# The state-space build moves from the first feed-forward into the mixing stage, and the first feed-forward's up products become block products

## The chip, the core and the metric

The kernel runs on one NeuronCore of one Trainium2 chip, in float32 throughout. The metric is the device time of one execution in microseconds (us). The engines are named as in the profile: PE (TensorE's matmuls) and PEld (its weight loads), DVE (VectorE), ACT (ScalarE), POOL (GpSimd) and SP (SyncE, which here issues the DMAs).

## The reference

The reference runs one hybrid block and then two further layers on 512 tokens of width 1024. Three parts of it matter here. The first is the mixing at the end of `token_mixer`: two branches (hyena and RWKV) are projected, gated and added.

```python
g_hy, g_rw = jnp.split(jax.nn.sigmoid(gate_cols), 2, axis=-1)
mixed = (g_hy * y_hy + g_rw * (y_rw @ p['rw_proj'])) @ p['w_out']
```

The second is the feed-forward that follows each of the two later mixers (sparse attention, and a diagonal state-space layer called S5). It has 22 tiles of 128 value channels and 22 of gate channels.

```python
up = h @ w_up                                        # 1024 -> 2 * 2816
up = causal depthwise convolution(up, 3 taps) + conv_b
val, gate = jnp.split(up, 2, axis=-1)
return (jax.nn.silu(gate) * val) @ w_down
```

The third is the S5 layer. Its matrices (powers of the transition, scaled input and output matrices, and the direct responses over 8 steps) depend on the weights alone and on no token:

```python
ab_re, ab_im = decay * jnp.cos(a_im * dt), decay * jnp.sin(a_im * dt)
bb_re, bb_im = coef * b                              # complex
x = associative_scan(ab * x + bb * u);  y = c_re * x_re - c_im * x_im + d * u
```

## The kernel before

Work is cut into stages. Each stage is one block with one instruction list per engine and semaphores between them, and it ends in a barrier of all engines (L84 to L91), so a stage starts when the slowest engine of the one before, SP included, is done. A weight ring (L118) of 3 slots of 2 MB is filled by SP: `load_ahead` (L144) issues each chunk's load as soon as the counter `used` says that the chunk 3 places earlier has been used up, and it blocks SP until then.

`Chain` (L106) makes an engine wait for its own last instruction. The order of work on each engine is the order written in its function; nothing is planned by a program.

**The mixing stage** (`mix_branches`, L1701) loops over 8 output tiles `i`. For each, PE makes 2 gate products of 8 matmuls (L1722) and 2 projections of 4 matmuls (L1729), all 128x128 by 128x512; ACT takes the sigmoid of the gates (L1742); DVE multiplies and adds (L1750, L1751). Tiles alternate between PSUM banks 0 to 3 and 4 to 7. SP only loads weights. In the trace a float32 matmul is two instructions. The stage is followed by `to_residual` (L1840), whose first product needs only weights that have landed.

**The first feed-forward** (`conv_ffn` with layer 0 and `side` set, L2736) makes its 22 pairs of up tiles plainly: 16 matmuls of 512 columns a pair (L2846; the first pair is made in the stage before). ACT copies with scale and bias (L2986), DVE adds the two other taps (L3139), ACT takes the silu, DVE multiplies (L3040). The down products (L2901) are block products: Winograd's form of Strassen's scheme, 7 products in place of 8, with sums of blocks made on DVE (`sums`, L3042).

**The second feed-forward** (layer 1, `side` None) makes only its first 2 pairs plainly. The other 20 are units `(j, c)` of 256 channels: 7 products of 4 matmuls of 256 columns (`block_sum`, L2859) in place of 8. DVE makes the sums of weight blocks (`unit_sums`, L3069) and joins the products (`unit`, L3094); ACT and DVE then convolve from SBUF (L2970, L3091).

**The build of the S5 matrices** (`S5Build`, L3232) is threaded through the first feed-forward's up products (L2848 to L2855, L2991 to L2997, L3148 to L3160). SP issues 19 small loads (L3288, L3290). A set-up follows: angles and factors on DVE and ACT, `pe_c` and `pe_cols` on PE, `dve_columns` and `dve_powers` on DVE. Then there are 8 steps. Step `i` is:

- `dve_inputs(i)` (L3493): fractions for the sine table, then the input matrix in `inP`. From step 1 on its first instruction waits until the table store of step `i - 1` has landed (`tab_stored`, L3498; what it then writes is scratch, not the table).
- `pe_turn(i)` (L3379): 8 transposes of `inP`. It waits for `dve_inputs(i)` and for the evacuation of step `i - 1` (`taps_copied`).
- `act_step(i)` (L3348): sines, and copies of the turned matrix.
- `dve_outputs(i)` (L3523): the output matrix `CP`, and the last of the table.
- `pe_taps(i)` (L3389): 32 small matmuls, after `dve_outputs(i)`; `dve_taps(i)` (L3545) evacuates them.
- SP's `sync_store(i)` (L3298): three stores to DRAM, `CP` (512 KB, in the trace `s_c_powers`), the turned matrix (512 KB, `s_work`) and the table (384 KB, `s_b`).

In the feed-forward `dve_outputs(i)` stands in one tile and `dve_inputs(i + 1)` in the next, with a tile's matmuls on PE and its convolution on DVE between them. `sync_blank` (L3292) writes 4 MB of zeros to `s5_taps`, and `sync_taps` (L3311) puts the 8-step responses into it with 64 small DMAs during the down products.

## Time and profile before

| | |
|---|---|
| median of 3 runs | 3606.65 us (3606.26 to 3608.77) |
| the profiled execution's own time | 3609.94 us |
| its span, first to last instruction | 3608.2 us |
| mean granted clock of PE | 0.97 of full |
| PE busy | 3281.7 us, 91% of the span |
| PEld, DVE, ACT, POOL busy | 49%, 40%, 17%, 0% |
| DMA moved | 689.83 MB, mean 191 GB/s |

The page's line of the span in 40 slices of 90 us reads, for PE and DVE:

```profile
PE   6978899898997988899989899989999976999998
DVE  2255666444113000000000135752666674157776
```

Each digit is the busy share of a slice in tenths. The mixing stage lies in slices 10 and 11 (861 to 1032 us), the first feed-forward in slices 28 to 33 (2515 to 2963 us) and the second in the last five (3203 to 3608 us). PE is busy nearly everywhere; DVE is almost idle in the mixing stage and busy in both feed-forwards.

### The profile page before, as it was taken

How to read it: one execution, taken by the hardware profiler on the slowest of the kernel's cores; microseconds unless marked ns; L12 is line 12 of the kernel's file. 1: busy time of each engine (PE TensorE's matmuls, PEld its weight loads, DVE VectorE, ACT ScalarE, POOL GpSimd, SP SyncE). 2: the span in 40 equal slices, each digit the busy share in tenths (PEclk: the TensorE clock that was granted, in tenths of full speed). 3: DMA queues.
4: the chain of work that ended last, by engine and by line, in shares of the span. 5: the costliest groups of instructions: out<-in, count | busy, mean ns of one | idle time of the engine just before them, and what ended most of it. 6: DMA issues, size and time to landing. Idle time of an engine off the chain costs nothing. (4 is left out here: it accounts for less than half of the span.)

```text
span 3608.2 us, 49891 instructions
## 1 busy us (share of the span) xinstructions
PE 3281.7 (91%) x21661; PEld 1750.7 (49%) x21661; DVE 1456.1 (40%) x2603; ACT 619.8 (17%) x1226; POOL 8.0 (0%) x40
## 2 busy tenths in 40 slices
PE   6978899898997988899989899989999976999998
PEld 3557787544444333333333343455444434468853
DVE  2255666444113000000000135752666674157776
ACT  2133332110012000000000122161222003031200
POOL 0000000000000000000000000000000000000000
PEclk9989999899997999999999999999999997999999
DMA  6134444311225999999999921102333564212233
GB/s 245 48 122 146 164 146 148 132 58 35 88 82 240 430 430 430 431 430 427 426 430 426 380 74 47 49 22 63 135 120 129 171 186 187 70 66 75 94 134 128
DMA packets 202974, 689.83 MB, mean 191 GB/s; under 512 B 31240, under 2 KB 96252, under 8 KB 176517
## 3 DMA queue, kind: packets, MB, share of 16 engines
q1 hardware_dynamic: 201768, 686.28, 48.8%
q8 instruction: 171, 2.80, 0.3%
q10 hardware_dynamic: 989, 0.36, 0.0%
q14 instruction: 46, 0.38, 0.0%
HBM read 661.94 MB, written 22.31 MB: 190 GB/s over the span
## 5 line engine op out<-in xcount | busy, mean ns | idle before, releaser
L2073 PE MATMUL banks<-weight_ring,xe_T 128*64 128x512 f32 x1312 | 295.3, 596 | 42.1 <-DMA weight_ring<-in_exp_w 39.9
L2846 PE MATMUL banks<-h_T,weight_ring 128*128 128x512 f32 x704 | 306.5, 594 | 2.1 <-PEq L91 2.1
L2846 PEld LDWEIGHTS banks<-h_T,weight_ring 128*128 128x128 f32 x704 | 132.2, 190 | 163.1 <-issue 163.0
L2073 PEld LDWEIGHTS banks<-weight_ring,xe_T 128*64 128x64 f32 x1312 | 90.3, 137 | 234.4 <-issue 159.4
L2089 PE MATMUL banks<-weight_ring,hid_T 128*64 128x512 f32 x656 | 147.0, 596 | 12.0 <-DMA weight_ring<-in_exp_w 12.0
L2409 PE MATMUL banks<-h_T,weight_ring 128*128 128x512 f32 x320 | 142.1, 597 | 0.0
L2073 PE MATMUL banks<-h_T,xe_T 128*64 128x512 f32 x464 | 105.5, 596 | 17.7 <-DMA h_T<-in_exp_w 17.6
L1722 PE MATMUL banks<-h_T,weight_ring 128*128 128x512 f32 x256 | 112.9, 600 | 3.9 <-PEq L91 3.9
L3774 PE MATMUL banks<-weight_ring,h_T 128*128 128x512 f32 x256 | 113.0, 603 | 2.6 <-PEq L91 2.6
L3139 DVE SCALAR_TENSOR_TENSOR conv<-banks,cols,conv 128x511 f32<-128x511 f32 (+1 forms) x96 | 71.9, 749 | 100.4 <-ACT conv L2986 97.8
L2236 DVE TENSOR_TENSOR hid<-silu,banks 128x1024 f32<-128x1024 f32 x16 | 19.5, 1221 | 222.9 <-issue 179.9
L2174 ACT ACTIVATE expert_out<-banks 64x512 f32<-64x512 f32 x32 | 18.9, 591 | 518.6 <-PE banks L2089 518.4
L2859 PE MATMUL banks<-token_sums,unit_sums 128*128 128x256 f32 x480 | 106.9, 379 | 0.0
L613 PE MATMUL banks<-h_T,weight_ring 128*128 128x512 f32 x224 | 97.8, 592 | 2.8 <-PEq L91 2.8
L2089 PEld LDWEIGHTS banks<-weight_ring,hid_T 128*64 128x64 f32 x656 | 45.2, 137 | 111.9 <-issue 90.8
L2409 PEld LDWEIGHTS banks<-h_T,weight_ring 128*128 128x128 f32 x320 | 59.6, 190 | 78.2 <-issue 76.5
L2859 PEld LDWEIGHTS banks<-token_sums,unit_sums 128*128 128x128 f32 x480 | 91.2, 190 | 12.4
L2241 DVE COPY hid_T<-banks 128x512 f32<-128x512 f32 x32 | 20.6, 686 | 189.3 <-PE banks L2104 189.3
L734 PE MATMUL banks<-h_T,weight_ring 128*128 128x512 f32 x192 | 86.8, 609 | 1.6 <-PEq L91 1.6
L421 PE MATMUL banks<-weight_ring,silu_c 128*32 128x512 f32 x576 | 75.3, 644 | 10.3 <-PEq L91 4.6
L2206 DVE TENSOR_SCALAR xe_T<-banks,mods_interleaved 128x128 f32<-128x128 f32 x32 | 10.9, 405 | 182.6 <-PE banks L2115 182.6
L1196 PEld LDWEIGHTS banks<-x 64*64 64x64 f32 x2304 | 71.2, 135 | 23.4 <-issue 10.1
(665 smaller groups left out, 5231.6 us busy)
## 6 DMA issues: line engine op xcount, KB each, us to landing
weight_ring<-in_exp_w SPq DMA_DIRECT2D x123, 2048.0 KB, 15.7
h_T<-in_exp_w SPq DMA_DIRECT2D x41, 2048.0 KB, 15.7
weight_ring<-in_ada_w SPq DMA_DIRECT2D x24, 2048.0 KB, 8.8
weight_ring<-in_ffn_w_up SPq DMA_DIRECT2D x44, 1024.0 KB, 6.3
weight_ring<-in_ffn_w_down SPq DMA_DIRECT2D x20, 2048.0 KB, 7.7
expert_out<-in_exp_w SPq DMA_DIRECT2D x19, 2048.0 KB, 19.1
weight_ring<-in_mod_w SPq DMA_DIRECT2D x12, 2048.0 KB, 8.6
spare<-in_exp_w SPq DMA_DIRECT2D x9, 2048.0 KB, 20.5
```

Of the source, the lines that this page charges most:

```text
L421: mm = pe.matmul(k.ps[32 * q:32 * q + 32, bank, :], k.silu[:, kt, :], w[:, kt, :], start=kt < 4, stop=kt >= 4)
L613: mm = pe.matmul(k.ps[:, b, :], w[:, kt, m * P:m * P + P], hT[:, kt, 0:L], start=kt == 0, stop=kt == 7)
L734: mm = pe.matmul(k.ps[:, bank(i), :], w[:, kt, m * P:m * P + P], hT[:, kt, 0:L], start=kt == 0, stop=kt == 7)
L1196: mm = pe.matmul(k.ps[half(g), bank, at(j, c)], piece(left, d, g, j, c), piece(right, d, g, j, c), start=True, stop=True)
L1722: mm = pe.matmul(k.ps[:, b + c, :], wg[:, c, kt, m * P:m * P + P], hT[:, kt, 0:L], start=kt == 0, stop=kt == 7)
L2073: mm = pe.matmul(k.ps[64 * half:64 * half + 64, 2 * c + b % 2, :], R.rows[:, e // 2 % 2, kt, (e % 2) * CAP:(e % 2 + 1) * CAP], w[:, r, 512 ...
L2089: mm = pe.matmul(k.ps[64 * o:64 * o + 64, 6 + e % 2, :], hidT[:, 4 * (c % 2) + r, 64 * h:64 * h + 64], w[:, r, 512 * o:512 * o + 512], sta ...
L2409: mm = pe.matmul(out, w[:, kt, m * P:m * P + P], hT[:, kt, :], start=kt == 0, stop=kt == 7)
L2846: mm = pe.matmul(k.ps[:, b + c, :], w[:, c, kt, m * P:m * P + P], hT[:, kt, :], start=kt == 0, stop=kt == 7)
L2859: mm = pe.matmul(k.ps[:, unit_bank[n], low_tokens], left[:, kt, :], right[:, kt, :], start=kt == 0, stop=kt == 3)
L3139: ins = dve.scalar_tensor_tensor(out=y, in0=k.ps[:, bank(i, c), 0:L - d], scalar=tap(i, c, s), in1=y, op0=ALU.mult, op1=ALU.add)
L3774: mm = pe.matmul(k.ps[:, 4 * c + t, :], g[:, kt, t * P:t * P + P], w[:, kt, :], start=kt == 0, stop=kt == 7)
```

## The change

`mix_branches` gets a `side` and works in 24 slots of 8 matmuls: slot `s` is part `s % 3` of tile `s // 3`, where parts 0 and 1 are the two gate products and part 2 is both projections. Gate products alternate between banks 0, 1 and 2, 3, the projections always use banks 4 and 5, and banks 6 and 7 (`pair`) are the build's. The build's steps stand in slots 8 to 23, two slots a step. All engines follow the same slot order.

```diff
-def mix_branches(k, hT, hy, rw, mixed):
+def mix_branches(k, hT, hy, rw, mixed, side):
+    SLOTS_IN, STEPS = 3 * DT, 8
+    step_at = lambda s: (s - STEPS) // 2 if s >= STEPS else None
+    gate_bank = lambda i: 2 * (i % 2)
+    loaded_by = (2, 2, 3, 4, 5, 6, 6, 7)
         @block.sync
         def _(sync):
+            side.sync_start(sync)
+            k.ring.load_ahead(sync, 1)
+            side.sync_blank(sync)
+            for i in range(8):
+                k.ring.load_ahead(sync, loaded_by[i])
+                side.sync_store(sync, i)
             k.ring.load_ahead(sync, 8)
+            side.sync_end(sync)
         @block.tensor
+            for s in range(SLOTS_IN):
...
+                    if i >= 2 and part == 0:
+                        pe.wait_ge(gated, i - 1)
...
+                    if i:
+                        pe.wait_ge(mixed_done, i)
...
+                if s == 2:
+                    side.pe_c(pe, pair)
+                if s == 4:
+                    side.pe_cols(pe, pair)
+                if s >= STEPS and s % 2 == 0:
+                    side.pe_turn(pe, step_at(s), pair)
+                if s >= STEPS and s % 2:
+                    side.pe_taps(pe, step_at(s), pair)
         @block.scalar
...
+                if s == 1:
+                    side.act_exp(act)
+                if s == 2:
+                    side.act_c(act, pair)
+                    side.act_waves(act)
+                if s >= STEPS and s % 2 == 0:
+                    side.act_step(act, step_at(s), pair)
         @block.vector
+            side.dve_blank(dve)
+            for s in range(SLOTS_IN):
+                if part == 2:
+                    dve.wait_ge(gated, i + 1)
+                    dve.wait_ge(products, i + 1)
+                    if i % 2:
+                        dve.sem_inc(k.ring.used, 1)
+                    g = gates[:, i % 2, :, :]
+                    link(dve.tensor_tensor(g, g, k.ps[:, 4:6, :], ALU.mult))
+                    dve.tensor_tensor(mixed[:, i, :], g[:, 0, :], g[:, 1, :], ALU.add).then_inc(mixed_done, 1)
+                if s == 1:
+                    side.dve_angles(dve, side_link)
+                if s == 2:
+                    side.dve_factors(dve, side_link)
+                if s == 4:
+                    side.dve_columns(dve, side_link, pair)
+                    side.dve_powers(dve, side_link)
+                    side.dve_inputs(dve, side_link, 0)
+                if s >= STEPS and s % 2 == 0:
+                    side.dve_outputs(dve, side_link, step_at(s))
+                if s >= STEPS and s % 2:
+                    if step_at(s) + 1 < 8:
+                        side.dve_inputs(dve, side_link, step_at(s) + 1)
+                    side.dve_taps(dve, step_at(s), pair)
```

The first feed-forward loses `side`. It now has 2 plain pairs and 20 units, as the second one has, with banks 0 and 1 for the first pair where the second has 0 and 4 (hence one added wait of unit 0 for `conved`). The 64 small DMAs move into its up products, 8 after each of 8 chunk loads, and now read from a DRAM copy of the responses, which `sync_end` writes at the end of the mixing stage:

```diff
-    units = [] if side else [(j, c) for j in range(1, FF_M) for c in range(2)]
-    plain = FF_T if side else 2
+    units = [(j, c) for j in range(1, FF_M) for c in range(2)]
+    plain = 2
             def _(sync):
+                if steps_follow:
+                    sync.wait_ge(k.s5_blanked, 16 * 4)
                 for j in range(11):
                     k.ring.load_ahead(sync, j + 1)
+                    if steps_follow and 1 <= j < 9:
+                        scatter_taps(k, sync, j - 1)
...
-    conv_ffn(k, k.hT, 0, S5Build(k, ctx))
+    conv_ffn(k, k.hT, 0, True)
...
     def sync_end(self, sync):
+        sync.wait_ge(self.sem["taps_copied"], 16)
+        sync.dma_start(self.k.s5_tap_rows, self.taps[:]).then_inc(self.sem["taps_kept"], 16)
+        sync.wait_ge(self.sem["taps_kept"], 16)
         for name in ("cp_stored", "in_stored", "tab_stored"):
             sync.wait_ge(self.sem[name], 16 * 8)
...
+def scatter_taps(k, sync, part):
+    t4, h = part // 2, part % 2
+    for j in range(STEP):
+        p0, c0 = 32 * t4 + 16 * h, SSM_C * j
+        sync.dma_start(k.s5_taps[c0:c0 + SSM_C, bass.DynSlice(t4, 8, step=4), h, c0:P],
+                       k.s5_tap_rows[p0:p0 + SSM_C, :, 0:P - c0]).then_inc(k.s5_stored, 16)
```

## Rows read from the trace of the kernel before

**Rows 1.** Busy time by stage (`us, busy (x)` per engine, granted clock, DMA share, GB/s).

```profile
861.01:1031.67 170.66, 166.74 (x385) 73.47 (x385) 15.30 (x16) 9.47 (x10) 0.00 (x0) 0.99 0.24 84
2515.40:2820.62 305.22, 304.13 (x1008) 138.75 (x1009) 198.42 (x393) 67.50 (x116) 0.00 (x0) 1.00 0.37 125
3202.67:3458.21 255.54, 255.54 (x1153) 218.95 (x1153) 187.95 (x334) 49.95 (x83) 0.00 (x0) 1.00 0.24 83
```

**Rows 2.** Timeline of PE, the mixing stage (start us, us, engine, line).

```profile
861.01 15.67 PE L1722 MATMUL banks<-h_T,weight_ring 128*128 128x512 f32 x32 [3.91 <-PEq L91]
...
876.51 3.60 PE L1729 MATMUL banks<-hyena_out,weight_ring 128*128 128x512 f32 x8
...
883.38 13.90 PE L1722 MATMUL banks<-h_T,weight_ring 128*128 128x512 f32 x32
...
1031.67 8.80 PE L1840 MATMUL banks<-weight_ring,mixed 128*128 128x512 f32 x16 [3.92 <-PEq L91]
```

**Rows 3.** Timeline of PE, both feed-forwards: first up and down products, last down product.

```profile
2515.40 27.70 PE L2846 MATMUL banks<-h_T,weight_ring 128*128 128x512 f32 x64 [1.04 <-PEq L91]
...
2820.62 7.03 PE L2901 MATMUL banks<-weight_ring,ffn_act 128*128 128x512 f32 x16
...
2957.05 1.02 PE L2901 MATMUL banks<-weight_ring,silu 128*128 128x512 f32 x2
...
3202.67 13.97 PE L2846 MATMUL banks<-h_T,weight_ring 128*128 128x512 f32 x32 [1.05 <-PEq L91]
...
3458.21 7.03 PE L2901 MATMUL banks<-weight_ring,ffn_act 128*128 128x512 f32 x16
...
3595.33 1.02 PE L2901 MATMUL banks<-weight_ring,silu 128*128 128x512 f32 x2
```

**Rows 4.** Timeline of PE, one insertion of the build in the first feed-forward.

```profile
2791.44 1.04 PE L3386 MATMUL banks<-square,s_work 128*128 128x128 f32 x8
2792.31 13.90 PE L2846 MATMUL banks<-h_T,weight_ring 128*128 128x512 f32 x32
```

**Rows 5.** Timeline of DVE: mixing stage, then the build's set-up and one step.

```profile
884.63 1.22 DVE L1750 TENSOR_TENSOR gates<-gates,banks 128x1024 f32<-128x1024 f32 x1 [24.64 <-ACT gates L1742]
...
885.89 0.69 DVE L1751 TENSOR_TENSOR mixed<-gates 128x512 f32<-128x512 f32 x1
...
2563.18 0.42 DVE L3452 COPY s_cols<-banks 128x256 f32<-128x256 f32 x1
...
2575.62 0.29 DVE L3484 TENSOR_TENSOR s_diag<-s_d,s_const 128x128 f32<-128x128 f32 x1
...
2782.40 0.42 DVE L3501 TENSOR_TENSOR s_b<-s_numbers,s_cols 128x256 f32<-128x256 f32 x1
...
2789.79 0.28 DVE L3548 COPY step_taps<-banks 128x112 f32<-128x112 f32 x1
...
2797.06 0.69 DVE L3491 TENSOR_TENSOR s_products_a<-s_powers,s_c 128x512 f32<-128x512 f32 x1
```

**Rows 6.** SP's table store in its last step, and stores with median us to landing.

```profile
2802.89 0.88 SPq L3309 DMA_DIRECT2D s_matrices<-s_b  x1
...
s_matrices<-s_c_powers SPq DMA_DIRECT2D x8, 512.0 KB, 2.8
...
s_matrices<-s_b SPq DMA_DIRECT2D x8, 384.0 KB, 4.2
```

**Rows 7.** DMA issues from 2597 to 2598 us: the first table store.

```profile
s_matrices<-s_b SPq DMA_DIRECT2D x1, 384.0 KB, 6.0
```

**Rows 8.** Busy time by stretch, just after the mixing stage.

```profile
1033.00:1034.00 1.00, 1.00 (x2) 0.37 (x2) 0.00 (x0) 0.12 (x1) 0.00 (x0) 0.50 0.93 377
```

**Rows 9.** DMA issues from 1027 to 1034 us.

```profile
weight_ring<-in_exp_w SPq DMA_DIRECT2D x1, 2048.0 KB, 8.0
```

**Rows 10.** DMA issues from 2820 to 2823 us.

```profile
weight_ring<-in_ffn_w_down SPq DMA_DIRECT2D x1, 2048.0 KB, 7.5
gain_row<-gain_rows SPq DMA_DIRECT2D x1, 512.0 KB, 8.2
```

More of the change, by code:

```diff
@@ L1706, in _ @@
         @block.sync
         def _(sync):
+            side.sync_start(sync)
[4 more added lines that the diff above has]
+                side.sync_store(sync, i)
             k.ring.load_ahead(sync, 8)
+            side.sync_end(sync)
         @block.tensor
         def _(pe):
-            for i in range(DT):
-                j, m, b = i // 2, i % 2, 4 * (i % 2)
-                if m == 0:
-                    k.ring.wait(pe, 2 * j)
+            for s in range(SLOTS_IN):
+                i, part = s // 3, s % 3
+                j, m = i // 2, i % 2
@@ L1716, in _ @@
                 wg = k.ring.chunk(2 * j).rearrange("p (c k n) -> p c k n", c=2, k=8)
                 wp = k.ring.chunk(2 * j + 1)[:, 0:2048].rearrange("p (c k n) -> p c k n", c=2, k=4)
-                if i >= 2:
-                    pe.wait_ge(mixed_done, i - 1)
-                for c in range(2):
+                if part < 2:
+                    if m == 0 and part == 0:
+                        k.ring.wait(pe, 2 * j)
+                    if i >= 2 and part == 0:
+                        pe.wait_ge(gated, i - 1)
@@ L1721, in _ @@
                     for kt in range(8):
-                        mm = pe.matmul(k.ps[:, b + c, :], wg[:, c, kt, m * P:m * P + P], hT[:, kt, 0:L], start=kt == 0, stop=kt == 7)
-                if m:
-                    mm.then_inc(k.ring.used, 1)
-                else:
-                    k.ring.wait(pe, 2 * j + 1)
-                for c, src in ((0, hy), (1, rw)):
-                    for kt in range(4):
-                        mm = pe.matmul(k.ps[:, b + 2 + c, :], wp[:, c, kt, m * P:m * P + P], src[:, kt, :],
-                                       start=kt == 0, stop=kt == 3)
@@ L1731, in _ @@
-                mm.then_inc(products, 1)
+                        mm = pe.matmul(k.ps[:, gate_bank(i) + part, :], wg[:, part, kt, m * P:m * P + P], hT[:, kt, 0:L], start=kt == 0, stop=kt == 7)
+                    if part:
+                        mm.then_inc(gate_products, 1)
+                else:
+                    if m == 0:
+                        k.ring.wait(pe, 2 * j + 1)
+                    if i:
+                        pe.wait_ge(mixed_done, i)
+                    for c, left in ((0, hy), (1, rw)):
+                        for kt in range(4):
+                            mm = pe.matmul(k.ps[:, 4 + c, :], wp[:, c, kt, m * P:m * P + P], left[:, kt, :], start=kt == 0, stop=kt == 3)
+                    mm.then_inc(products, 1)
@@ L1744, in _ @@
         @block.vector
         def _(dve):
[L1746 to L1751 removed]
+            link, side_link = Chain(dve, linked), Chain(dve, side.sem["side_linked"])
+            side.dve_blank(dve)
@@ new lines, in _ @@
+            for s in range(SLOTS_IN):
+                i, part = s // 3, s % 3
+                if part == 2:
+                    dve.wait_ge(gated, i + 1)
+                    dve.wait_ge(products, i + 1)
+                    if i % 2:
+                        dve.sem_inc(k.ring.used, 1)
[16 more added lines that the diff above has]
+                    side.dve_taps(dve, step_at(s), pair)
@@ L2752, in conv_ffn @@
     JOINS = 7
-    last_unit = {b: i for i in range(FF_T) for b in (2 * (i % depth), 2 * (i % depth) + 1)}
     ends = ((1, 2, 3, 4, 5, 6, 7), (1, 2, 6, 7, 4, 5, 3))
@@ L2845, in _ @@
                             for kt in range(8):
[L2846 removed]
+                                mm = pe.matmul(k.ps[:, bank(i, c), :], w[:, c, kt, m * P:m * P + P], hT[:, kt, :], start=kt == 0, stop=kt == 7)
                         mm.then_inc(products, 1)
[L2848 to L2855 removed]
                 def block_sum(u, n, left, right):
@@ L2878, in _ @@
                         pe.wait_ge(joined, JOINS * (u - 1) + 4)
+                    else:
+                        pe.wait_ge(conved, 1)
                     block_sum(u, 5, wsum[:, 0], hsum[:, 0])
```

160 lines of the change are left out of this document (38 added, 122 removed).

## The prediction

> **What bounds the kernel now.** I read the page's slices first, then the busy time by stage, then the timelines of PE, DVE and SP. PE sets the time in all three stretches that the change touches: it is busy 166.7 of 170.7 us in the mixing stage, 304.1 of 305.2 us in the up products of the first feed-forward and all 255.5 us in those of the second [rows 1]. In the mixing stage DVE works 15.3 us, so it seems to have room for the build; with it, the first feed-forward's up products keep DVE busy 198.4 us. Two questions decide: what the block products save, and whether PE still sets the pace of the mixing stage when the build is threaded through 170 us in place of 305.
>
> **What the first feed-forward saves.** After the change its program is that of the second one, with the same tiles, so the second one's own rows price it. From the first up product of the stage to the last down product the first takes 2957.05 - 2515.40 = 441.65 us, the second 3595.33 - 3202.67 = 392.66 us [rows 3]. The difference is 49.0 us. It can be seen in parts: a plain pair is 16 matmuls, two slots of 6.87 us [rows 2], so 13.7 us and 21 of them 288.5 us. Of the 305.2 us the other 16.7 are the build on PE; one insertion of turns costs 2792.31 - 2791.44 = 0.87 us [rows 4]. The up products alone fall from 305.2 to 255.5 us; the down products take 136.4 us in the one and 137.1 us in the other. What moves with it on SP is 64 small DMAs, from the down products to the up products, 8 of them behind each of 8 chunk loads. I cost them at nothing: a chunk lasts PE two units, some 24 us, and is loaded two chunks before it is due, so a block of 8 issues delays a load that has tens of us to spare. If that cover were gone, PE and DVE's block sums would wait for each chunk. The added wait for `conved` in unit 0 stands behind the first plain pair (13.7 us of PE), by when DVE's first convolution is done. I take -49.0 us, with -47 and -50 as ends.
>
> **What the mixing stage pays: PE.** Time runs from its first matmul (861.01). A slot is 883.38 - 876.51 = 6.87 us; the first two take 15.5 us, as the clock falls after the idle time at the stage's start [rows 2]. Slots alone: 15.5 + 22 x 6.87 = 166.6 us, as now. The build adds 18 insertions of 0.7 to 0.9 us, 14.4 us. If PE set the pace, its last slot would end at about 182 us. The start of the build has slack: the 19 loads and the factors have until the end of slot 4, 37 us in.
>
> **The DVE path.** I follow it. `dve_columns` starts at 37.7 us (15.5 + 3 x 6.87 + the two insertions). It and the powers take 2575.62 + 0.29 - 2563.18 = 12.7 us, `dve_inputs(0)` 2789.79 - 2782.40 = 7.4 us [rows 5], which gives 57.9 us. Behind them on DVE is queued the gating of tile 1, 1.95 us (1.22 + 0.69 and the link between [rows 5]), for which the projections of tile 2 (slot 8) now wait, since all projections share one pair of banks. PE idles 1.6 us and ends slot 8 at 66.8; the gating of tile 2 ends at 69.0, and there `dve_outputs(0)` starts.
>
> **One step.** From the start of `dve_outputs(i)` (2797.06) to SP's issue of the table store (2802.89) are 5.83 us [rows 5, 6]. Now `dve_inputs(i + 1)` comes next on DVE, and its first instruction waits until that store has landed; before, a whole tile lay between, and the wait was free. The landing takes 4.2 us after the issue [rows 6]. Then 7.4 us of inputs and 0.4 us of evacuating the taps. Sum: 5.83 + 4.2 + 7.4 + 0.4 = 17.8 us. PE needs for the same step 2 x 6.87 + 0.87 + 0.75 = 15.4 us. So DVE and the store's round trip set the pace, and PE idles at each turn, since `pe_turn(i + 1)` waits for inputs and evacuation.
>
> From `dve_outputs(0)` to `dve_outputs(7)` there are seven such steps, 124.7 us. To them come:
>
> - gatings in slots 14 and 20, ahead of `dve_outputs`: 2 x 1.95 = 3.9 us. Those in slots 11 and 17 fall into the wait for the landing.
> - the first table store, which now takes 6.0 us [rows 7]: 1.8 us.
> - the clock. PE's idle time is about 2 us at most turns and over 4 us at those ahead of slots 11, 17 and 23 (at the first, PE is through slot 10 at 82.2 us and DVE with inputs and evacuation at 86.8 or later). After 3.9 us of idle the granted clock fell to 0.50, the 1.2 GHz level, for a few us [rows 2, 8], and 16 matmul instructions took 8.80 us, where 16 take 7.03 us undisturbed [rows 2, 3]: 1.8 us. In slots 11 and 17 DVE waits for PE's projections: 1.0 us for the turn, 6.87, 1.8 and 2.15 for the gating are 11.8 us after the start of `dve_outputs`, where the store lands at 10.0. So 2 x 1.8 = 3.6 us; without a fall the two tie and it is nothing.
>
> `dve_outputs(7)` starts at 69.0 + 124.7 + 3.9 + 1.8 + 3.6 = 203.0 us. PE's last slot ends 1.0 + 1.8 + 6.87 = 9.7 us later, at 212.7.
>
> **The end of the stage.** Now 170.66 us end 4.0 us after PE's last slot: 1.25 us of sigmoid (884.63 - 883.38), 1.95 of gating, 0.8 of barrier [rows 2, 5]. After the change SP also has to store the taps and wait for them. The barrier waits for SP. The last `used` count lets SP issue the 2 MB load of the first expert weights at about 213.0; in the trace it takes 8.0 us [rows 9]. The 512 KB store follows 2.5 us behind it. Alone, such a store lands in 2.8 us [rows 6]; 512 KB issued right behind 2 MB landed after that, 8.2 us against 7.5 us from their own issues [rows 10]. I take the queued case: 213.0 + 8.0 + 1.0 + 0.8 = 222.8 us. The unqueued one gives 219.1. `to_residual` starts later by 222.8 - 170.66 = 52.1 us. Semaphores to clear are only moved.
>
> **The sum.** -49.0 + 52.1 = +3.1 us. Against the profiled execution's 3609.94 us that is 3613.0. That execution lies 3.3 us above the median of the runs, so for the median I say 3606.65 + 3.1 = 3609.8 us. The stages are in series, and the DMA-bound expert stage moves as a whole, so nothing after gives any of it back. No change and a change under 0.2% (7.2 us) can't be told apart by a measurement here; the forecast is within that.
>
> Ends of the unknown costs: no fall of the clock -5.4, first store at 4.2 us -1.8, tap store unqueued -3.7, together 3599 us. All landings at the 6.0 us of [rows 7]: 6 x 1.8 = 10.8, of which 3.6 cover the clock's share, +7.2, 3617 us.
>
> **A rule against the row.** The table store's 4.2 us are measured behind two stores of 512 KB issued 0.4 and 0.9 us earlier. The Trainium skill, "DMA: Bandwidth & Descriptors", section "Anatomy of one DMA — SWDGE (gpsimd) path", prices one DMA at about 2.0 us fixed plus its bytes at 436 GB/s. By that estimate 384 KB would land in 2.9 us, and the seven steps would be 9.1 us shorter in sum. The row shows 4.2, and the two stores ahead are still there after the change, so the row is used.
>
> **Rivals.**
>
> - Short landings (chance 0.12). If the store behaves as one alone, 2.8 us [rows 6], each step loses 1.4 us and the first 1.8 more, 11.6 in all; in slots 11 and 17 PE's 11.8 us then stand against 8.6, which gives back 2 x 1.4. Net -5.7: 3601 us. For it: SP waits for nothing between the three. Against: in all of the last seven steps it was 4.2.
> - The build rides free under PE (0.07). Then PE's last slot ends at 182.6 and the stage at 192.9: +22.2 - 49.0 = -26.8, 3580 us. It needs a landing under 1.8 us, or DVE ahead by more than a step; no row shows either.
> - Slower: long landings (0.20). Weight loads of 1 and 2 MB now follow the table stores of steps 1 and 2 at once and may share engines with them, and the store's wait is bare in all seven steps. At 6.0 us each it is 3617 us, +10.3. It turns to slower once the mean landing is above about 5.2 us.
> - The feed-forward doesn't do what its program says (0.05): the 64 DMAs, now from DRAM to DRAM, hold up the chunk loads. At 8 times some 6 us the saving is gone: +48, about 3658 us. Against: 24 us a chunk, and DMA is used to 0.24 of its capacity in the second's up products [rows 1].
> - The forecast, 0.56, with 3599 to 3615 us as its own range.
>
> **How the numbers follow.** Faster by over 0.2%: the free ride, 0.07, a part of the short landings, 0.05, and the forecast's tail, 0.05: 0.17. Slower: most of the long landings, 0.16, the feed-forward, 0.05, the forecast's tail, 0.07: 0.28. Same: 0.55. The range goes from 3592 to 3620 us; it leaves out the free ride and the failed feed-forward and some tails.
>
> **What would show it.** In the changed kernel the mixing stage should take some 220 us, with idle time of PE before each turn (L3386's counterpart) released by DVE, 2 us in most and 4 us in three, and idle time of DVE ahead of `dve_inputs` released by the table's DMA. Steps should be 17.8 us apart. SP should end the stage with the tap store. The first feed-forward should show 255 us of up products without a wait. The prediction is wrong if the turns are 15.4 us apart, if the landings differ from 4.2 us, or if PE waits for weights in either stage.

## The result and the profile after

The changed kernel takes 3614.81 us in the median of 20 runs (3607.68 to 3619.75), the kernel before beside it 3608.57 us (3604.43 to 3613.29). The ratio is 1.0016, 95% interval 1.001 to 1.0022. The change is a small loss, +6.2 us in the medians; forecast were +3.1 us and "the same".

| | before | after | forecast |
|---|---|---|---|
| median us | 3608.57 | 3614.81 | +3.1 |
| span of the profiled execution | 3608.2 | 3614.1 | |
| mixing stage | 170.66 | 224.91 | 222.8 |
| first feed-forward, first up to last down product | 441.65 | 392.72 | 392.7 |
| PE busy | 3281.7 | 3263.5 | |
| mean granted clock | 0.970 | 0.965 | |

So the 49 us and the 52 us that the forecast set against each other are both there, as 48.9 and 54.3 us. Busy time by stage, kernel after (columns as in [rows 1]; the mixing stage, then both feed-forwards' up products):

```profile
860.13:1085.04 224.91, 191.77 (x721) 88.41 (x721) 133.74 (x297) 47.89 (x72) 0.00 (x0) 0.93 0.45 146
2569.30:2824.84 255.54, 255.54 (x1152) 218.96 (x1153) 187.81 (x334) 49.99 (x83) 0.00 (x0) 1.00 0.28 92
3208.53:3464.07 255.54, 255.54 (x1152) 218.96 (x1153) 187.82 (x334) 49.98 (x83) 0.00 (x0) 1.00 0.24 83
```

The first feed-forward's row is now that of the second to 0.01 us in PE; the 64 small DMAs show only in the DMA share, 0.28 against 0.24. The mixing stage is another picture: PE was busy 166.7 of 170.7 us [rows 1] and is now busy 191.8 of 224.9, at a granted clock of 0.93. 33 us of idle time stand in a stage that PE had filled, so something other than PE sets the pace there. Who waits for whom in that stage (us in total, times, longest):

```profile
DVE s_b L3482 <- DMA s_matrices<-s_b: 28.4, 6, 6.5
...
PE banks L3367 <- DVE step_taps L3530: 21.9, 7, 6.2
...
PE banks L1896 <- PEq L91: 9.7, 1, 9.7
```

Read the second row first. PE waits 21.9 us ahead of its turns (L3367) for the last thing that DVE does in a step (L3530). DVE in turn (first row) stands 28.4 us at the head of `dve_inputs` until the table store (`s_matrices<-s_b`) has landed; that is six times and not seven, since in step 1 the gating of slot 11 comes first, and DVE stands there for PE's projections. The last 9.7 us are the end of the stage. DVE's timeline, the wait behind the stores of steps 2 and 3:

```profile
980.59 0.43 DVE L3482 TENSOR_TENSOR s_b<-s_numbers,s_cols 128x256 f32<-128x256 f32 x1 [6.49 <-DMA s_matrices<-s_b]
...
1000.25 0.43 DVE L3482 TENSOR_TENSOR s_b<-s_numbers,s_cols 128x256 f32<-128x256 f32 x1 [4.64 <-DMA s_matrices<-s_b]
```

PE's timeline, the turns with some of what follows them:

```profile
948.98 1.94 PE L3367 MATMUL banks<-square,s_work 128*128 128x128 f32 x8 [6.19 <-DVE step_taps L3530]
...
968.73 1.06 PE L3367 MATMUL banks<-square,s_work 128*128 128x128 f32 x8 [2.08 <-DVE step_taps L3530]
...
988.39 1.94 PE L3367 MATMUL banks<-square,s_work 128*128 128x128 f32 x8 [4.01 <-DVE step_taps L3530]
990.12 9.00 PE L1740 MATMUL banks<-h_T,weight_ring 128*128 128x512 f32 x16
...
1008.04 1.07 PE L3367 MATMUL banks<-square,s_work 128*128 128x128 f32 x8 [1.22 <-DVE step_taps L3530]
...
1085.04 50.59 PE L1896 MATMUL banks<-weight_ring,mixed 128*128 128x512 f32 x112 [9.73 <-PEq L91]
```

These turns are 19.75, 19.66 and 19.65 us apart, where PE's own work is 15.4 us by the sum in the prediction (15.45 us between turns that do not wait, experiment 1). Behind the idle times of 6.19 and 4.01 us the eight 128x128 transposes of a turn take 1.94 us instead of 1.06, and behind the second of them 16 gate matmuls take 9.00 us instead of 7.03. The granted clock from 989 to 992 us is 0.50, the 1.2 GHz level:

```profile
989.00:992.00 3.00, 3.00 (x10) 1.97 (x9) 2.90 (x5) 1.08 (x2) 0.00 (x0) 0.50 0.01 3
```

SP's queue at the end of the stage:

```profile
1074.74 0.35 SPq L161 DMA_DIRECT2D weight_ring<-in_exp_w  x1
1077.04 0.34 SPq L3302 DMA_DIRECT2D s_tap_rows<-step_taps  x1
1085.00 0.32 SPq L1887 DMA_DIRECT2D gain_row<-gain_rows  x1
```

The tap store is issued 2.3 us behind the 2 MB load and lands after 6.9 us, where a 512 KB store with nothing just ahead of it took 2.8 us [rows 6].

One caution for all that follows. The profiled executions differ by some us before the stage in question, where the kernels are alike: the mixing stage starts between 854.45 and 863.13 us. So stages are compared in the traces, and whole kernels by the ratios of their timed runs.

### The profile page after: what moved, and what is told of

The parts are those of the page before. It is cut to its first block and busy times, and to the rows that moved or that the text cites. A ratio compares the mean times of both kernels' runs of the same rounds, so it can differ in the third digit from the quotient of the medians.

```text
span 3614.1 us, 51233 instructions
## 1 busy us (share of the span) xinstructions
PE 3263.5 (90%) x22141; PEld 1850.2 (51%) x22141; DVE 1564.3 (43%) x2827; ACT 641.2 (18%) x1255; POOL 8.0 (0%) x40
## 3 DMA queue, kind: packets, MB, share of 16 engines
q1 hardware_dynamic: 201912, 686.81, 48.9%
## 5 line engine op out<-in xcount | busy, mean ns | idle before, releaser
L2888 PE MATMUL banks<-token_sums,unit_sums 128*128 128x256 f32 x960 | 213.7, 379 | 0.0
L2888 PEld LDWEIGHTS banks<-token_sums,unit_sums 128*128 128x128 f32 x960 | 182.4, 190 | 24.8
L2888 PE MATMUL banks<-h_T,weight_ring 128*128 128x256 f32 x640 | 151.2, 379 | 0.0
L3114 DVE TENSOR_TENSOR products_kept<-products_kept,banks 128x256 f32<-128x256 f32 x280 | 111.5, 417 | 78.6 <-PE banks L2888 68.5
L2466 PE MATMUL banks<-h_T,weight_ring 128*128 128x512 f32 x320 | 142.1, 597 | 0.0
L3106 DVE SCALAR_TENSOR_TENSOR conv<-products_kept,cols,conv 128x511 f32<-128x511 f32 (+1 forms) x160 | 120.0, 750 | 46.6 <-ACT conv L2997 42.4
L2888 PEld LDWEIGHTS banks<-h_T,weight_ring 128*128 128x128 f32 x640 | 121.6, 190 | 17.4 <-issue 1.0
L1740 PE MATMUL banks<-h_T,weight_ring 128*128 128x512 f32 x256 | 117.7, 616 | 3.9 <-PEq L91 3.9
L2997 ACT ACTIVATE conv<-products_kept,cols 128x512 f32<-128x512 f32 x80 | 60.7, 806 | 331.7 <-DVE products_kept L3114 331.7
L614 PE MATMUL banks<-h_T,weight_ring 128*128 128x512 f32 x224 | 97.8, 592 | 2.8 <-PEq L91 2.8
L2466 PEld LDWEIGHTS banks<-h_T,weight_ring 128*128 128x128 f32 x320 | 59.6, 190 | 78.2 <-issue 76.5
L735 PE MATMUL banks<-h_T,weight_ring 128*128 128x512 f32 x192 | 86.8, 609 | 1.6 <-PEq L91 1.6
```

The source lines that it names most:

```text
L614: mm = pe.matmul(k.ps[:, b, :], w[:, kt, m * P:m * P + P], hT[:, kt, 0:L], start=kt == 0, stop=kt == 7)
L735: mm = pe.matmul(k.ps[:, bank(i), :], w[:, kt, m * P:m * P + P], hT[:, kt, 0:L], start=kt == 0, stop=kt == 7)
L1740: mm = pe.matmul(k.ps[:, gate_bank(i) + part, :], wg[:, part, kt, m * P:m * P + P], hT[:, kt, 0:L], start=kt == 0, stop=kt == 7)
L2466: mm = pe.matmul(out, w[:, kt, m * P:m * P + P], hT[:, kt, :], start=kt == 0, stop=kt == 7)
L2888: mm = pe.matmul(k.ps[:, unit_bank[n], low_tokens], left[:, kt, :], right[:, kt, :], start=kt == 0, stop=kt == 3)
L2997: ins = act.activation(conv[:, t, c, :], kinds[:, c, t, :], ACT.Identity, scale=tap(2 * j + t, c, 2), bias=k.col("ffn_conv_b_2", 44 * laye ...
```

## The experiments

All are the changed kernel with one edit or several. "Stage" is the mixing stage from PE's first gate matmul to its first one in `to_residual`, 224.91 us in the changed kernel.

### 1. The wait for the landing, moved

```diff
     def dve_inputs(self, dve, link, i):
-        if i:
-            dve.wait_ge(s["tab_stored"], 16 * i)
     def dve_outputs(self, dve, link, i):
...
+        if i:
+            dve.wait_ge(s["tab_stored"], 16 * i)
         rho = self.tab[:, 2, :].rearrange("p (t k) -> p t k", k=N_STEP)
```

> The changed kernel with one wait moved: the vector engine waits for the table store of the step before not ahead of dve_inputs, which writes nothing of the table, but in dve_outputs just ahead of the first write to the table. Theory (the bare landing sets the pace of the mixing stage): the wait comes 7.4 us or more later, so a landing of 4.4 to 6.2 us is hidden. Per step the vector engine then has 5.8 + 7.4 + 0.4 + 1.3 (gating, mean) = 14.9 us against 15.4 us of PE, so PE sets the pace: turns 15.4 to 16 us apart where the changed kernel shows 19.6 in the mean, almost no idle time ahead of them, the last slot of PE at 183 to 188 us of the stage instead of 215, the stage 193 to 198 us instead of 224.9, the whole 27 to 32 us below the changed kernel: 3583 to 3588 us, faster than before. Rival A (the vector engine's own work or the scalar engine's part of a step sets the pace, the landing lies beside it): steps stay near 18 to 19 us, the gain is under 8 us. Rival B (the stage's growth is mostly PE's added work and the clock, the landing only part): the stage stays above 205 us.

Measured: 3592.84 us, ratio to the kernel before 0.9958 (0.9944 to 0.9971). The stage takes 201.75 us. Timeline of DVE (end of one step, start of the next):

```profile
936.15 0.29 DVE L3524 TENSOR_SCALAR s_b<-s_b 128x256 f32<-128x256 f32 x1
...
936.35 0.42 DVE L3480 TENSOR_TENSOR s_b<-s_numbers,s_cols 128x256 f32<-128x256 f32 x1
```

The table is finished at 936.44 us and the next step's first instruction starts at 936.35, with no idle time, although the store that it used to wait for takes 5.9 us to land. On PE five of the seven turns now follow without a wait, 15.5 us behind the one before, and two have this:

```profile
961.86 1.06 PE L3367 MATMUL banks<-square,s_work 128*128 128x128 f32 x8 [2.08 <-DVE step_taps L3530]
...
1063.39 46.80 PE L1896 MATMUL banks<-weight_ring,mixed 128*128 128x512 f32 x104 [13.37 <-PEq L91]
```

What follows: the bare landing set the pace. The wait stood 12.5 us of DVE's work ahead of DVE's first write to the table (941.18 to 953.72 us in the changed kernel: 7.4 us of inputs, then the taps and the output matrix), and that cost the stage 23 us, more than three times the whole loss. ScalarE writes to the table too, its sines, and keeps its own wait for the landing; it held ScalarE twice, for 2.6 and 1.0 us, and the turns behind that did not wait. Both rivals fall. The whole came down by 0.58% of the kernel before, some 21 us by the two ratios, where 27 to 32 us were expected. The stage, expected at 193 to 198 us, missed by 4 to 9 us, for two reasons that the rows name. Two turns still wait 2.1 us each, since DVE waits 2.7 us for PE's projections in slots 11 and 17 with `dve_inputs` queued behind. And the end of the stage grew from 9.7 to 13.4 us: the tap store now lands after 10.5 us, issued behind the last tables and the 2 MB load, which come closer together.

### 2. The tap store ahead of the expert load

```diff
+            side.sync_keep(sync)
             k.ring.load_ahead(sync, 8)
             side.sync_end(sync)
```

`sync_keep` holds the first two lines of `sync_end`: the wait for the last taps and the store.

> The changed kernel with SP's last two steps swapped: the 512 KB store of the taps is issued ahead of the 2 MB load of the first expert weights. Theory (the store lands late because it is queued behind 2 MB): its landing falls from 6.9 us to about 2.8 us, the stage loses 3 to 6 us (it ends after the gating of the last tile or the store's landing, whichever is later), PE's idle time before the next stage falls from 9.7 to 4 to 6 us, and the whole is 3 to 6 us shorter: 3609 to 3612 us. Rival (a store that begins while a large load starts shares the engines with it and lands just as late): no change within 1 us. Second rival: the expert load starts 1 to 2 us later and the expert stage, which is bound by its loads, gives back as much.

Measured: 3609.56 us, ratio 1.0007 (0.9998 to 1.0015). The stage takes 220.07 us, PE's idle time ahead of the next one 5.77 us:

```profile
1075.13 0.34 SPq L3303 DMA_DIRECT2D s_tap_rows<-step_taps  x1
1075.51 0.43 SPq L161 DMA_DIRECT2D weight_ring<-in_exp_w  x1
1079.14 0.32 SPq L1888 DMA_DIRECT2D gain_row<-gain_rows  x1
```

The landing falls from 6.9 to 2.9 us, though the 2 MB load starts 0.4 us behind it. What counts is who stands ahead in SP's queue. 4.0 of the stage's 4.8 us are this; the rest lies in the steps, where PE's turns wait 20.8 us in sum instead of 21.9 (some landings were shorter; experiment 3 has the reason). The whole was to be 3 to 6 us shorter; its ratio fell by 0.0009, some 3 us, but the two intervals overlap, so only the stage shows the gain. The expert load, issued some 0.8 us later against PE's last taps, costs nothing that can be seen: from `to_residual` on, the traces differ by several us among kernels that are alike there.

### 3. Why some landings take 6 us

Landings of the eight table stores in the changed kernel, in order: 6.0, 5.0, 6.2, 4.4, 6.1, 4.4, 4.4, 4.4 us, where the forecast had 4.2 for all but the first. My first thought was the weight loads that SP issues right behind the stores of steps 1, 2 and 4.

```diff
             for i in range(8):
+                if i:
+                    sync.wait_ge(side.sem["tab_stored"], 16 * i)
                 k.ring.load_ahead(sync, loaded_by[i])
```

> The changed kernel with one wait more on SP: the weight loads of an iteration are issued only after the table store of the step before has landed, so no load shares the way with that store. Theory (the landings of 6.2 and 6.1 us in steps 2 and 4, and 5.0 us in step 1, come from the 2 MB and 1 MB weight loads issued right behind them; 4.4 us is the landing without): steps 1, 2 and 4 land in 4.4 us, the two steps of 21.5 and 19.6 us shrink by about 1.7 us each, the stage by 3 to 4 us to about 221 us. The first landing, with no load behind it, stays at 6.0 us. Rival (the lengthening is due to something else, as the first store's 6.0 us is): landings stay at 6, no change.

Measured: 3614.73 us, ratio 1.002 (1.0011 to 1.0028), the stage 225.32 us. The landings are 6.0, 4.4, 6.0, 4.4, 4.3, 4.4, 4.4, 4.4 us. Step 1 lost its 0.6 us, as expected, but step 2 stayed at 6.0 us with nothing of SP's behind it. The theory is wrong for the long ones, the rival right. The stage did not shrink by the 3 to 4 us expected, and the whole can't be told from the changed kernel: the steps lost 0.5 us in sum, but the tap store landed in 7.5 us. The DMA traffic around the stores of step 2 (971.4 to 978.6 us) and of step 3 (992.6 to 998.2 us) tells more; the GB/s line cuts each window into 40 slices:

```profile
GB/s 0 0 0 0 23 353 375 341 330 432 353 387 387 353 353 353 330 375 364 375 359 359 324 358 370 347 251 46 34 23 23 23 23 23 28 23 6 0 0 0
...
q8 instruction: 1, 0.02, 0.8%
...
s_matrices<-s_b SPq DMA_DIRECT2D x1, 384.0 KB, 6.0
```

```profile
GB/s 0 0 0 0 0 0 102 322 380 439 336 395 263 424 439 366 366 424 366 380 366 278 395 410 351 410 322 329 373 351 336 344 329 344 307 51 0 0 0 0
...
s_matrices<-s_b SPq DMA_DIRECT2D x1, 384.0 KB, 4.4
```

In step 3 the traffic stops as a block. In step 2 it drops to a tail of 23 GB/s that lasts 1.6 us, about a sixteenth of the 360 before, as if one of the 16 DMA engines were late with its share. And the window of step 2 holds one packet of the instruction queue, 16 KB, which that of step 3 does not. This held for every table store in the changed kernel and in experiments 1 to 3: with such a packet inside 5.1 to 6.2 us, without one 3.8 to 5.0 us, but for one of 5.7 us. (The table store of step 4 has the packet in the changed kernel and in experiment 1 and not in experiments 2 and 3: 6.1 and 5.1 us against 3.8 and 4.3.) In the kernel before, the first store, 6.0 us [rows 7], has one too, and the seven others, all 4.2 us, have none before they land.

To test it I moved the packets. 128 waits that are already satisfied in PE's program, behind slot 4, move the rest of that program on:

```diff
                 if s == 4:
                     side.pe_cols(pe, pair)
+                    for _ in range(128):
+                        pe.wait_ge(side.sem["small_done"], 1)
```

> The changed kernel with 128 waits that are already satisfied put into PE's program after slot 4, ahead of the steps, so that all of PE's later program lies 128 instructions further on. Observation: each table store that landed in 5.9 to 6.2 us had one packet of the instruction queue (16 KB) within it, in steps 0, 2 and sometimes 4, and none that landed in 4.4 us had. Theory (a packet of PE's program fetched on one of the 16 DMA engines delays that engine's share of the store): the packets now fall elsewhere in the steps, and the landings of about 6 us are in exactly those steps whose stores have such a packet in them; steps 0 and 2 land in 4.4 us unless one falls there. Rival A (the first and third store are slow for their addresses or buffers): steps 0 and 2 stay at 6.0 us with no packet in them. Rival B (the packets belong to another engine's program): packets and long landings stay in steps 0 and 2.

Measured: 3615.72 us in one run; the stage 228.4 us, 3.5 more, of which 2.1 are the waits themselves. The landings are now 4.4, 5.0, 5.0, 6.1, 4.4, 6.3, 4.4, 4.2 us. Steps 0 and 4 have lost their long landing, steps 3 and 5 have one. The DMA traffic around the store of step 3 (993.5 to 1001 us):

```profile
GB/s 0 0 0 0 0 229 371 393 382 306 437 382 361 393 382 371 306 371 415 360 306 350 366 426 322 317 99 0 5 11 11 11 22 27 22 22 0 0 0 0
...
q8 instruction: 1, 0.02, 0.8%
...
s_matrices<-s_b SPq DMA_DIRECT2D x1, 384.0 KB, 6.1
```

Packets stand in the windows of steps 3 and 5 alone. Rivals A and B fall: the long landings moved, and the packets moved with PE's program. The Trainium skill, "DMA: Bandwidth & Descriptors", section "Queues, rings and completion order", says that each DMA engine takes turns between its queues a packet at a time; by that rule a 16 KB packet of another queue holds up the one engine that carries it, and the trace agrees, with a tail of a sixteenth of the traffic. It agrees in part only: the packet kept its engine for some 0.9 us (0.8% of 16 engines in 7.2 us), the tail lasts 1.6 us, and what fills the rest is not shown. The 5.0 us of steps 1 and 2 have no packet. There a weight load is issued behind the store, which in step 1 is worth 0.6 us (5.0 us in the changed kernel, 4.4 with the load held back). It isn't regular: the store of step 4 has a load behind it as well, and landed here in 4.4 us. Nor are packets the only cause of a long landing: in experiment 6, in the three kernels whose steps start at slot 7, the table store of step 4 took 7.6 to 7.7 us without one, issued 1.6 us behind two weight loads of 512 KB.

### 4. The block products alone

The build stays in the mixing stage; the first feed-forward's up products are plain again, without block sums (21 plain pairs, the tiles and banks of the kernel before).

> One part alone: the build in the mixing stage as in the changed kernel, the first feed-forward's up products as plain products (21 pairs of 13.7 us), without block sums and without build. Theory: the 49 us saved there are 33.0 us of cheaper products (288.5 - 255.5) and 16.7 us of the build taken off PE, less 0.7 us in the down products. So this kernel is 32 us slower than the changed one, 3646 to 3648 us; first up product to last down product take 425 us, the mixing stage 225 us as in the changed kernel. Rival (the build's share of the saving is larger, since it also made PE wait there): under 27 us slower than the changed kernel. Rival (the block products save less than their count says, since their sums make PE wait): under 27 us as well, but with waits of PE in the changed kernel's up products, where the trace shows 4 us.

Measured: 3644.23 us, ratio 1.0106 (1.0092 to 1.012). That is 38.4 us above the kernel before on its chip, 32.2 more than the changed kernel's 6.2. The timeline of PE:

```profile
2572.76 288.64 PE L2893 MATMUL banks<-h_T,weight_ring 128*128 128x512 f32 x672 [1.04 <-PEq L91]
2861.24 7.03 PE L2940 MATMUL banks<-weight_ring,ffn_act 128*128 128x512 f32 x16
```

The up products take 2861.24 - 2572.76 = 288.48 us without one idle time, first up to last down product 424.7 us. So of the 49 us, 33 are the cheaper up products (288.5 - 255.5) and 17 the build taken off PE (441.7 - 424.7), less 0.7 us in the down products, as the forecast had split them.

### 5. The wait made longer

Each table is stored a second time, to a tensor that nothing reads, and `dve_inputs` waits for both, as does ScalarE ahead of its sines.

> The changed kernel with the disputed wait made longer: each table is stored a second time, to a tensor that nothing reads, and dve_inputs waits for both. The last of both lands some 1.1 us later (384 KB more at the 350 GB/s that the stores show). Theory (the landing is on the path in each step): each of the seven steps grows by the lengthening of its landing, the stage by 6 to 10 us to 231 to 235 us, somewhat more where it makes the clock fall once more. Rival (the landing is hidden in some steps): under 4 us.

Measured: 3628.32 us in one run; the stage 231.24 us, 6.3 more.

```profile
952.68 1.94 PE L3370 MATMUL banks<-square,s_work 128*128 128x128 f32 x8 [7.02 <-DVE step_taps L3533]
...
1073.37 1.94 PE L3370 MATMUL banks<-square,s_work 128*128 128x128 f32 x8 [4.99 <-DVE step_taps L3533]
```

The second copy lands 4.4 to 6.0 us after an issue 0.5 to 0.9 us behind the first's. PE waits 26.7 us ahead of its seven turns instead of 21.9, and runs at the lower level behind four of them. The extra wait comes through to the stage: this is the counter-test of experiment 1. The whole grew by more than the stage, the span by 12.4 us; 3.0 of them lie ahead of the stage and 3.0 between `to_residual` and the end of the experts, where the two kernels are alike, so the test rests on the stage alone.

### 6. What is late next

The remaining runs take the waits that each run showed, one after the other.

First both edits of experiments 1 and 2:

> The changed kernel with both edits: the wait for the table store in dve_outputs, and the tap store issued ahead of the 2 MB expert load. With the wait alone the stage took 201.75 us, of which 13.4 us lay between PE's last slot and the next stage (the tap store landed 10.5 us after its issue). Theory (the two gains add): the last slot still ends at 188 us, the tail falls to the 5.8 us that the other edit alone showed, the stage to 194 us and the whole by 7.6 us to some 3585 us. Rival (the tail is bound by the last table store, issued 3 us before the tap store): the tail stays above 8 us.

Measured: 3586.07 us, ratio 0.9945 (0.9931 to 0.996); the stage 195.79 us, its tail 5.79 us. The gains add. The stage was expected at 194 us; 1.7 us of the difference are one fall of the clock, behind an idle time of 2.1 us (16 gate matmuls in 8.73 us instead of 7.03).

The same with `dve_inputs` ahead of the gating in the slots where both stand:

```diff
             for s in range(SLOTS_IN):
                 i, part = s // 3, s % 3
+                if STEPS <= s < STEPS + 14 and (s - STEPS) % 2:
+                    side.dve_inputs(dve, side_link, step_at(s) + 1)
                 if part == 2:
                     dve.wait_ge(gated, i + 1)
...
-                    if step_at(s) + 1 < 8:
-                        side.dve_inputs(dve, side_link, step_at(s) + 1)
```

> Both edits of the first run of this set, steps from slot 8, and in the slots where a gating and dve_inputs meet on the vector engine, dve_inputs goes first. Theory (the two idle times of 2.1 us at turns come from the vector engine waiting 2.7 us for PE's projections in slots 11 and 17 with dve_inputs queued behind): both vanish, PE's last slot ends at 184 us, the stage at 190 us, the whole at some 3581 us. Rival (the gating, now 7.4 us later, holds up the projections three slots on, or the last gating): no gain or a loss.

Measured: 3578.06 us, ratio 0.9925 (0.9909 to 0.9942); the stage 189.49 us. No turn waits any more. Between slot 8 and the end PE has no idle time at all:

```profile
916.43 3.67 PE L1751 MATMUL banks<-hyena_out,weight_ring 128*128 128x512 f32 x8 [1.54 <-DVE mixed L1796]
...
1045.96 50.69 PE L1897 MATMUL banks<-weight_ring,mixed 128*128 128x512 f32 x112 [5.80 <-PEq L91]
```

Both edits with the steps starting at slot 7 instead of 8, so that PE's last slot follows the last taps:

> As the run before, and the eight steps begin at slot 7 in place of 8, so the last slot of PE follows the last taps. Theory: the last taps' evacuation and their store lie beside the last slot (6.9 us) and the gating; the tail is 3.9 us as in the kernel before, the wait of 1.6 us in slot 8 falls to 0.7 us; the idle times of 2.1 us at turns where the gating on the vector engine waits for PE's projections stay, two or three of them. The stage takes 192 to 193.5 us, 1 to 2 us below the run before. Rival (the tap store lies on the path even then): no gain.

Measured: 3589.73 us, ratio 0.9957 (0.9942 to 0.9972); the stage 200.02 us. This was a miss, and the stage is 4.2 us longer than in the first run of this set. Three turns wait 2.1 us where I had allowed two or three, but the tail is 8.43 us, not 3.9. The rival was right: the tap store is on the path even then. SP's queue shows why:

```profile
1044.32 0.37 SPq L161 DMA_DIRECT2D weight_ring<-in_w_out  x1
1044.74 0.51 SPq L3294 DMA_DIRECT2D s_matrices<-s_c_powers  x1
1045.29 0.47 SPq L3296 DMA_DIRECT2D s_matrices<-s_work  x1
1045.81 0.78 SPq L3299 DMA_DIRECT2D s_matrices<-s_b  x1
1046.63 1.07 SPq L3303 DMA_DIRECT2D s_tap_rows<-step_taps  x1
```

The 2 MB load of `w_out` waits for a ring slot that comes free late, and the last tables, ready some us before, stand behind it in SP's queue and then behind its 2 MB on the wire. The tap store lands after 12.7 us.

All four edits together have the same fault:

> All four edits together: wait in dve_outputs, tap store first, steps from slot 7, dve_inputs ahead of the gating. Theory: PE sets the pace throughout, 15.5 + 22 x 6.87 + 14.4 us and under 1 us of wait in slot 8 make 181 to 182.5 us to the end of its last slot, the tail 3.9 us, the stage 185 to 187 us; the whole 3576 to 3580 us, 0.7 to 0.9% faster than the kernel before. Rival (with PE at its pace the vector engine, 14.9 us of 15.4 us a step, falls behind at the gatings): turns 16 us or more apart, the stage above 190 us.

Measured: 3573.96 us, ratio 0.9917 (0.9902 to 0.9932); the stage 191.08 us, its tail is 7.53 us and the tap store lands in 11.7 us. PE's last slot ends 183.6 us into the stage. The whole fell within the forecast of 0.7 to 0.9% (in us it lies 2 below, at 3576 to 3580 expected), and the stage, at 185 to 187 us, did not: the tail was to be 3.9 us.

The mend, on top of all four edits, is one number, the place of that load in SP's order:

```diff
-    loaded_by = (2, 2, 3, 4, 5, 6, 6, 7)
+    loaded_by = (2, 2, 3, 4, 5, 6, 6, 6)
```

> All four edits, and SP issues the last 2 MB load of the stage behind the last stores of the build instead of ahead of them. With it ahead, SP waited for the ring slot until 1030.4 us and all four stores then landed 9.8 to 11.7 us after their issue, so the stage ended 7.5 us after PE's last matmul. Theory (the 2 MB ahead are what makes them late): the tables go out some 4 us sooner, the tap store lands in 3 to 5 us beside PE's last slot, the tail falls to 3.9 us as in the kernel before, the stage from 191.1 to 187.5 us, the whole by 3.6 us to some 3570 us. Rival (the next stage now waits for that load, 3 us later): PE idles ahead of the second chunk of the next stage and gives it back.

Measured: 3574.9 us, ratio 0.9909 (0.9893 to 0.9926). The stage takes 186.64 us and its tail 3.07 us:

```profile
1037.78 0.34 SPq L3303 DMA_DIRECT2D s_tap_rows<-step_taps  x1
1038.16 0.43 SPq L161 DMA_DIRECT2D weight_ring<-in_w_out  x1
...
1047.44 0.34 SPq L1888 DMA_DIRECT2D gain_row<-gain_rows  x1
```

```profile
1047.47 48.30 PE L1897 MATMUL banks<-weight_ring,mixed 128*128 128x512 f32 x112 [3.07 <-PEq L91]
```

The tap store lands in 3.0 us, beside PE's last slot, and the next stage runs its 112 matmuls without waiting for the later load. The stage came out as expected (187.5 us), the whole did not show the 3.6 us: the two last kernels can't be told apart as wholes, their intervals overlap. Both are 0.8 to 0.9% faster than the kernel before, and clearly faster than the changed one. Of the build's cost, the stage has given back 224.9 - 186.6 = 38.3 us; what is left above 170.7 us is 16.0 us, nearly the 14.4 us of PE work that the build adds.

## Why the prediction came out as it did

The forecast "the same" was right for a change too small to act on, and the mechanism was right; the measured change lies within the 0.2% by its median, with the interval's upper end just above. Its size is twice the forecast's +3.1 us, and one term of the sum was mis-sized. Step by step:

**The first feed-forward, -49.0 us.** Measured 441.65 - 392.72 = 48.9 us. Taking the second one's rows as the price of the first was exact, since the program is the same. The split into products and build was confirmed by experiment 4 (32 us of 49 for the products, counted over up and down products together). The 64 DMAs cost nothing; the rival that they hold up the loads fell.

**The start of the steps.** `dve_outputs(0)` was to start 69.0 us into the stage and did at 929.31 - 860.13 = 69.2 us. PE's wait in slot 8 was to be 1.6 us and is 1.55.

**One step.** Start to start, the seven steps of DVE measure 19.4, 19.8, 21.5, 17.8, 19.6, 19.7 and 17.8 us. By the forecast's sum they are 19.6, 19.6, 19.8, 17.8, 19.6, 19.8 and 17.8. Six of seven agree within 0.2 us. The third is 1.8 us longer, and here lies the step that failed: **the landing, taken as 4.2 us for every store but the first.** The row behind it was real ("in all of the last seven steps it was 4.2"), but it was read as a property of the store, where it is one of the moment. The store of step 2 had a packet of PE's program in it and took 6.2 us, and the seven that a step waits for took 4.4 to 6.2 us, none 4.2 (experiment 3). "If the landings differ from 4.2 us" was one of the prediction's own signs of being wrong.

**The clock.** Falls were placed at slots 11, 17 and 23, from the idle times of over 4 us ahead of them. The one ahead of slot 17 is 1.22 us, with no fall: PE had run at the lower level two slots before, and its own slowness used up the gap. Falls stand behind the idle times of 6.19, 4.01, 3.92 and 4.00 us. That the fifth step still measures the forecast's 19.6 us is chance: a landing of 6.1 us took the place of the 1.8 us of the clock. That term had the right size for the wrong reason.

**The end of the stage.** Forecast 10.1 us from PE's last slot to the next stage, measured 9.7. The queued case was the right one, as experiment 2 shows: with the order swapped the store lands in 2.9 us.

**The sum.** 0.2 us at the start, 1.5 in the steps, 0.8 in PE's last slot (behind a fall of the clock) and -0.4 at the end make 224.9 instead of 222.8 us. With the feed-forward's 48.9 the two stages give +5.3 us where the forecast had +3.1; the spans differ by 5.9, and the remaining 0.6 us is within what stages outside the change vary.

**The rivals.** Short landings and the free ride under PE fell: no landing in the changed kernel was shorter than 4.4 us. The long landings came half true: the seven that a step waits for are 5.2 us in the mean, just where the forecast had that rival begin to decide, but two of them (steps 1 and 4) fell into what the forecast already had for slots 11 and 17, and the cause was another than the weight loads that it named, but for some 0.6 us in step 1. That border was itself put somewhat low: the forecast's sum already holds 6.0 us for the first store and 3.6 us for the clock, and by these terms the 4.1 us that were missing to 0.2% need a mean nearer 5.6. The Trainium skill, "DMA: Bandwidth & Descriptors", section "Anatomy of one DMA — SWDGE (gpsimd) path", gave an estimate of 2.9 us for a 384 KB DMA; the section is on DMAs issued by GpSimd, and these are SP's; the traces differ, with 3.8 to 6.2 us in the changed kernel and experiments 2 and 3, and keeping to the row was right.

What the forecast did not ask is whether the wait had to stand where it did. It sized it, called it bare, and let it stand. Its own rival "the build rides free under PE" was nearly what the last kernel of experiment 6 reached, 186.6 us against the 192.9 it gave for the stage, not by a shorter landing but by a later wait, with the three other edits and SP's order.

## What to carry to other kernels

When work is moved from under a long cover to under a short one, list its waits for transfers and ask of each what comes first that really needs it; a wait that was free in steps of 29 us (two tiles of the first feed-forward) cost some 4 us in each step of 15. Put small stores that someone waits for ahead of large loads in a queue, and never behind a load whose buffer is not yet free: the order in the queue was worth 4.0 us of landing in experiment 2 and 8.7 in the last one. And price a moved step by several landings from different moments, not by the most frequent one.

## What was not expected of the hardware

- A packet of the instruction queue (16 KB) on one DMA engine while a 384 KB store was in flight made the store land in 5.1 to 6.3 us, mostly 6.0, instead of 4.4 (all steps of the changed kernel and experiments 1 to 3 and the shifted one), with a tail of 23 GB/s for 1.6 us in the one looked at. Moving PE's program by 128 instructions moved the long landings from steps 0, 2 and 4 to steps 3 and 5.
- A 512 KB store landed in 2.9 to 3.0 us when a 2 MB load was issued 0.4 us behind it, in 6.9 to 8.5 us when it was issued 2.3 us behind the load (the changed kernel and four experiments), in 10.5 us behind three stores and the load, and in 11.7 to 12.7 us behind the load and three stores.
- In the changed kernel PE's clock fell behind idle times of 3.9 to 6.2 us, 8 transposes taking 1.28 to 1.94 us instead of 1.06 (0.50 was read behind the 4.01 us; behind the others the slower instructions tell it), and those behind 2.1 us took 1.06. In the experiments it was less sharp: behind one 4.01 us (experiment 2) the transposes took 1.06 and only the next 8 matmuls were slow (5.29 us instead of 3.60), and behind idle times of 2.1 us 16 matmuls took 7.03 us in most cases but 8.5 to 8.7 in three (the shifted fetch and the first and third kernels of experiment 6). A stage that idles costs twice, and taking the idle times away gave both back: the stage's granted clock went from 0.93 to 0.99 with `dve_inputs` ahead of the gating.
